# Opening of a three-layer block: modulation pieces, input and first weights moved into one queue, four piece buffers, tables issued later

**Profiler page.** The page is one execution under the profiler, slowest core; times in us unless marked ns, Lnnn a source line. Parts: engine busy times, 40 slices in busy tenths (PEclk is TensorE's granted clock), DMA queues, the critical chain, the costliest instruction groups (busy, mean ns, idle before and its releaser), DMA issues.

```text
span 1812.3 us, 28865 instructions
## 1 busy us (share of the span) xinstructions
PE 1656.3 (91%) x10394; PEld 1342.3 (74%) x10394; DVE 853.3 (47%) x1462; ACT 745.4 (41%) x1150; POOL 651.1 (36%) x375
## 2 busy tenths in 40 slices
PE   3998978868799998999999998999998999999997
PEld 3786667755476667878888887788886878888885
DVE  4618877655875552642121225566663452211125
ACT  1332333322575443623232336767673632323232
POOL 4345320002442114544444444232323544444441
PEclk9899999998899999999999998899999999999998
DMA  9522210001221122233333331122221232333331
GB/s 304 160 84 70 70 47 3 3 2 53 58 58 41 35 59 82 59 93 93 94 94 102 93 107 56 47 70 69 69 69 55 69 99 82 105 93 93 94 103 59
DMA packets 250941, 140.33 MB, mean 77 GB/s; under 512 B 10105, under 2 KB 242640, under 8 KB 250848
## 3 DMA queue, kind: packets, MB, share of 16 engines
q1 hardware_dynamic: 249008, 135.02, 25.6%
q10 hardware_dynamic: 832, 2.36, 0.3%
q0 software_dynamic: 1008, 1.66, 0.3%
HBM read 136.93 MB, written 2.10 MB: 77 GB/s over the span
## 4 chain that ended last, share of the span: by engine, by line
issue 54%; PE 17%; POOL 13%; DVE 7%; ACT 3%; DVEq 2%; DMA 2%; POOLq 1%; ACTq 0%; SPq 0%
POOL w_low L558 12%; PE bank L726 8%; PE bank L1016 2%; DVE bank L1974 2%; DMA w_ada_piece<-in_w_ada 1%; DVEq L2416 1%; PE bank L1176 1%; PE bank L1203 1%; PE bank L1175 1%; DVE tmp L1974 1%; DVE v_centred L1974 1%; PE bank L1158 1%; DVE sum_sq L1974 1%; POOL w_low_z L573 0%; DMA w_raw<-in_mlp_w 0%
## 5 line engine op out<-in xcount | busy, mean ns | idle before, releaser
L558 POOL TENSOR_TENSOR w_low<-w_raw,w_high 128x1024 fp32r<-128x1024 f32 (+2 forms) x222 | 525.9, 2370 | 1032.6 <-ACT w_high L1443 1032.3
L726 PE MATMUL bank<-act_high,w_high 128*128 128x512 f32 x992 | 397.2, 400 | 12.9 <-POOL w_low L558 10.2
L726 PE MATMUL bank<-act_high,w_low 128*128 128x512 f32 x992 | 388.1, 391 | 0.0
L726 PE MATMUL bank<-act_low,w_high 128*128 128x512 f32 x992 | 388.0, 391 | 0.0
L1443 ACT ACTIVATE w_high<-w_raw 128x1024 fp32r<-128x1024 f32 (+2 forms) x222 | 223.5, 1007 | 276.1 <-PE bank L726 255.2
L726 PEld LDWEIGHTS bank<-act_high,w_high 128*128 128x128 f32 x992 | 186.6, 188 | 67.2 <-POOL w_low L558 14.4
L726 PEld LDWEIGHTS bank<-act_high,w_low 128*128 128x128 f32 x992 | 186.6, 188 | 40.6
L726 PEld LDWEIGHTS bank<-act_low,w_high 128*128 128x128 f32 x992 | 186.7, 188 | 39.5 <-issue 2.4
L726 PE MATMUL bank<-hid_high,w_high 128*128 128x512 f32 x488 | 190.5, 390 | 4.2 <-DVE mix_out L2640 4.1
L726 PE MATMUL bank<-hid_low,w_high 128*128 128x512 f32 x488 | 190.0, 389 | 0.0
L726 PE MATMUL bank<-hid_high,w_low 128*128 128x512 f32 x488 | 189.9, 389 | 0.0
(11 more groups left out here) (538 smaller groups left out, 2827.3 us busy)
## 6 DMA issues: line engine op xcount, KB each, us to landing
w_raw<-in_mlp_w SPq DMA_DIRECT2D x128, 512.0 KB, 4.0
w_raw<-in_hgrn_w_in SPq DMA_DIRECT2D x32, 512.0 KB, 4.0
w_raw<-in_w_in SPq DMA_DIRECT2D x29, 512.0 KB, 3.9
w_ada_piece<-in_w_ada SPq DMA_DIRECT2D x6, 2048.0 KB, 13.5
w_raw<-in_w_out SPq DMA_DIRECT2D x8, 512.0 KB, 3.9
w_raw<-in_mla_w_o SPq DMA_DIRECT2D x8, 512.0 KB, 4.0
w_raw<-in_hgrn_w_o SPq DMA_DIRECT2D x8, 512.0 KB, 3.9
w_raw<-in_mla_w_in SPq DMA_DIRECT2D x6, 512.0 KB, 3.9
```

The source lines that it names most:

```text
L558: gp.tensor_tensor(WL[:, c0 % 2, 0:kt, 0:m], WR[:, c0 % 2, 0:kt, 0:m], WH[:, c0 % 2, 0:kt, 0:m].bitcast(F32), ALU.subtract).then_inc(w_lo, 1)
L726: mm = pe.matmul(bank[0:m, :], w[:, s, k, 0:m], a[:, k0 + k, :], start=(k == 0 and w is WH and a is hi), stop=(k == kt - 1 and w is WL))
```

**Starting point.**

- median of 3 runs: 1822.78 us (1819.93 to 1822.82)
- profiled execution, its own time: 1813.98 us
- its span in the profile: 1812.3 us
- TensorE matmul busy: 1656.3 us (91%)
- VectorE / ScalarE / GpSimd busy: 853.3 / 745.4 / 651.1 us
- TensorE busy in 40 to 50 us, granted clock: 5.91 us, 0.50
- TensorE busy in 50 to 60 us, granted clock: 8.69 us, 0.76
- TensorE busy in 60 to 70 us, granted clock: 9.97 us, 1.00

**Computes.**

```python
mod = jax.nn.silu(c) @ w_ada + b_ada            # c: 1 x 1024, w_ada: 1024 x 3072
shift, scale, gate = [m[:, None, :] for m in jnp.split(mod, 3, axis=-1)]
h = x * (1 + scale) + shift                     # x: 512 x 1024
p = h @ w_in                                    # in blocks of 128 columns
...
v = jnp.einsum('gts,bcsgd->bctgd', w_m, v) + ...  # w_m: causal part of w_spatial, needed after 12 blocks
```

**Modification.**

- Four piece buffers in place of two. Pieces 0 to 3 no longer wait for one another; two buffers share the space of the split activations.
- The input moves from ScalarE's queue to the sync queue, behind pieces 0 to 3, followed by the first two weight blocks. Pieces 4 and 5 follow, after a wait for the first low activation; the third weight block stands behind them.
- GpSimd issues the table loads after the low parts of the first two weight blocks (before: ahead of everything); masking `w_spatial` moves behind the low parts of the first twelve.
- TensorE sums piece 2 ahead of the input's transposes and piece 3 behind the first two transposed tiles. ScalarE evicts four transposed tiles, with the first two high parts in between, and the other four between the modulated tiles.

```diff
--- before.py
+++ after.py
@@ -88,7 +88,7 @@
         XTOK = at("x_tok", 72, [P, TT, D])
         ROWS = at("param_rows", 199, [P, 2, P])
         CSIL = at("c_act", 200, [P, 2 * KT])
-        ADA = at("w_ada_piece", 88, [P, 2, KT, T])
+        ADA = [at(f"w_ada_piece{n}", (88, 104, 40, 56)[n], [P, KT, T]) for n in range(4)]
 
         VTOK = at("v_tok", 173, [P, TT * NH, HB])
         VC = at("v_centred", 181, [P, TT * NH, HB])
@@ -295,7 +295,7 @@
         x_loaded, c_loaded, par_loaded = sem("x_loaded"), sem("c_loaded"), sem("par_loaded")
         bc_loaded = sem("bc_loaded")
         pos_loaded = sem("pos_loaded")
-        ada_loaded = [sem("ada_loaded0"), sem("ada_loaded1")]
+        ada_loaded = [sem(f"ada_loaded{n}") for n in range(4)]
         w_loaded = [sem("w_loaded0"), sem("w_loaded1")]
         w_hi, w_lo = sem("w_hi"), sem("w_lo")
         job_done = sem("job_done")
@@ -388,6 +388,7 @@
             engine.sem_inc(nm_dve, 1)
 
         SBANK = (2, 3, 7, 2)
+        X_BANK = (0, 1, 2, 3, 4, 5, 2, 3)
         PILOT = 2
         GLN, BLN = MOD[:, 0:KT], MOD[:, KT:2 * KT]
         LAT_BANK = (PB[1], PB[0], PB[4], PB[5], PB[1], PB[0])
@@ -431,12 +432,12 @@
         def _(sp):
             sp.dma_start(CSIL[:, 0:KT], c.rearrange("a (p j) -> (a p) j", j=KT)).then_inc(c_loaded, 16)
             for n in range(6):
-                if n >= 2:
-                    sp.wait_ge(ada_part, n - 1)
                 if n == 4:
+                    sp.dma_start(XTOK[:, :, :], x[0].rearrange("(t p) d -> p t d", p=P)).then_inc(x_loaded, 16)
                     for j in range(2):
                         sp.dma_start(WR[:, j, :, :], w_in_v[:, :, j * P:(j + 1) * P]).then_inc(w_loaded[j], 16)
-                sp.dma_start(ADA[:, n % 2], ada_v[:, :, n * T:(n + 1) * T]).then_inc(ada_loaded[n % 2], 16)
+                    sp.wait_ge(act_lo, 1)
+                sp.dma_start(ADA[n % 4][:, :, :], ada_v[:, :, n * T:(n + 1) * T]).then_inc(ada_loaded[n % 4], 16)
 
             def load(c0, src, r=0, kt=8, m=P):
 
@@ -539,6 +540,61 @@
                     gp.dma_start(ROWS[r:r + n, t, :], src).then_inc(par_loaded, 16)
                     n_dma += 1
                 at_row += n
...
+            low(0)
+            low(1)
             gp.dma_start(WSP[:, :, :], w_spatial.rearrange("g t s -> t g s")).then_inc(bc_loaded, 16)
             gp.dma_start(LVG[:, :], ln_v_g.rearrange("g d -> (g d)").partition_broadcast(P)).then_inc(bc_loaded, 16)
             gp.dma_start(LVB[:, :], ln_v_b.rearrange("g d -> (g d)").partition_broadcast(P)).then_inc(bc_loaded, 16)
@@ -548,66 +604,12 @@
                     .then_inc(bc_loaded, 16)
             gp.dma_start(WUA[0:64, :], w_up).then_inc(bc_loaded, 16)
             gp.dma_start(WUA[64:128, :], a_up).then_inc(bc_loaded, 16)
+            with gp.Fori(1, B0 // 2) as i:
+                for s in range(2):
+                    low(s, i * 2)
             gp.wait_ge(bc_loaded, 16 * 7)
             gp.affine_select(out=WSP[:, :, :], in_=WSP[:, :, :], compare_op=ALU.is_ge, fill=0.0, base=0,
                              pattern=[[0, NH], [-1, P]], channel_multiplier=1).then_inc(wsp_masked, 1)
...
-            with gp.Fori(0, B0 // 2) as i:
-                for s in range(2):
-                    low(s, i * 2)
             low(B0)
             low(B0 + 1)
             low(B0 + 2)
@@ -755,20 +757,20 @@
 
             modulation(0)
             modulation(1)
+            modulation(2)
             pe.wait_ge(par_loaded, 16 * sum(1 for r in rows if r[0]))
             for t in range(2):
                 mm = pe.transpose(PB[7][:, t * P:(t + 1) * P], ROWS[:, t, :], IDENT[:, :])
             mm.then_inc(par_turned, 1)
             pe.wait_ge(x_loaded, 16)
             for k in range(KT):
+                if k == 2:
+                    modulation(3)
                 if k >= 6:
-                    pe.wait_ge(x_read, k - 5)
+                    pe.wait_ge(x_read, k - 3)
                 for t in range(TT):
-                    mm = pe.transpose(PB[k % 6][:, t * P:(t + 1) * P], XTOK[:, t, k * P:(k + 1) * P], IDENT[:, :])
+                    mm = pe.transpose(PB[X_BANK[k]][:, t * P:(t + 1) * P], XTOK[:, t, k * P:(k + 1) * P], IDENT[:, :])
                 mm.then_inc(x_turned, 1)
-            modulation(2)
-            modulation(3)
-            pe.wait_ge(x_read, KT)
 
             def part(c, bank_credit, use, k0, k1, hi=AH, lo=AL):
 
@@ -1430,8 +1432,6 @@
 
         @block.scalar
         def _(act):
-            act.wait_ge(ada_loaded[0], 16)
-            act.dma_start(XTOK[:, :, :], x[0].rearrange("(t p) d -> p t d", p=P)).then_inc(x_loaded, 16)
             act.wait_ge(c_loaded, 16)
             act.activation(CSIL[:, KT:2 * KT], CSIL[:, 0:KT], ACT.Silu).then_inc(c_ready, 1)
 
@@ -1442,17 +1442,26 @@
                     act.wait_ge(job_done, c0 - 1 + r)
                 act.activation(WH[:, c0 % 2, 0:kt, 0:m], WR[:, c0 % 2, 0:kt, 0:m], ACT.Copy).then_inc(w_hi, 1)
 
-            for k in range(KT):
+            def x_evicted(k):
+
                 act.wait_ge(x_turned, k + 1)
-                act.activation(XH[:, k, :], PB[k % 6][:, :], ACT.Copy).then_inc(x_read, 1)
+                act.activation(XH[:, k, :], PB[X_BANK[k]][:, :], ACT.Copy).then_inc(x_read, 1)
+
+            x_evicted(0)
+            x_evicted(1)
             high(0)
             high(1)
+            x_evicted(2)
+            x_evicted(3)
             act.drain()
+            act.sem_inc(free["a"], 2)
             act.wait_ge(mod_ready, 1)
-            act.sem_inc(free["a"], 2)
             for k in range(KT):
+                act.drain()
                 act.activation(AH[:, k, :], XH[:, k, :], ACT.Identity, scale=MOD[:, KT + k:KT + k + 1],
                                bias=MOD[:, k:k + 1]).then_inc(act_hi, 1)
+                if k + 4 < KT:
+                    x_evicted(k + 4)
             for i in range(3 * JA):
                 if i:
                     high(A0 + i + 1)
@@ -1986,11 +1995,11 @@
 
             def weigh(n):
 
-                dve.wait_ge(ada_loaded[n % 2], 16 * (n // 2 + 1))
+                dve.wait_ge(ada_loaded[n % 4], 16 * (n // 4 + 1))
                 if n >= 2:
                     dve.wait_ge(ada_done, n - 1)
                 for j in range(KT):
-                    acc, w, cj = TMP[n % 2 * 2 + j % 2], ADA[:, n % 2, j, :], CSIL[:, KT + j:KT + j + 1]
+                    acc, w, cj = TMP[n % 2 * 2 + j % 2], ADA[n % 4][:, j, :], CSIL[:, KT + j:KT + j + 1]
                     if j < 2:
                         dve.tensor_scalar(acc[:, :], w, cj, None, MUL)
                     else:
@@ -2002,17 +2011,18 @@
 
             weigh(0)
             weigh(1)
+            weigh(2)
+            weigh(3)
             dve.wait_ge(par_turned, 1)
             dve.tensor_copy(COL[:, 0:n_rows], PB[7][:, 0:n_rows])
-            weigh(2)
-            weigh(3)
+            dve.drain()
             dve.wait_ge(ada_done, 4)
             tt(MOD[:, 0:2 * KT], PB[6][:, 0:2 * KT], col("b_ada", 0, 2 * KT), ADD)
             dve.drain()
             dve.tensor_scalar(MOD[:, KT:2 * KT], MOD[:, KT:2 * KT], 1.0, None, ADD).then_inc(mod_ready, 1)
             dve.drain()
-            dve.wait_ge(x_read, KT)
             for k in range(KT):
+                dve.wait_ge(x_read, k + 1)
                 t = TMP[4 + k % 2]
                 dve.tensor_scalar(t[:, :], XH[:, k, :], MOD[:, KT + k:KT + k + 1], MOD[:, k:k + 1], MUL, ADD)
                 dve.drain()
```

More of the change, by code:

```diff
@@ L541, in _ @@
                 at_row += n
[L542 to L553, removed]
             def low(c0, r=0, kt=8, m=P):
@@ L606, in _ @@
                              pattern=[[-1, JA * P]], channel_multiplier=HB).then_inc(sel_ready, 1)
-            with gp.Fori(0, B0 // 2) as i:
+            low(0)
+            low(1)
+            gp.dma_start(WSP[:, :, :], w_spatial.rearrange("g t s -> t g s")).then_inc(bc_loaded, 16)
+            gp.dma_start(LVG[:, :], ln_v_g.rearrange("g d -> (g d)").partition_broadcast(P)).then_inc(bc_loaded, 16)
+            gp.dma_start(LVB[:, :], ln_v_b.rearrange("g d -> (g d)").partition_broadcast(P)).then_inc(bc_loaded, 16)
+            for a in range(2):
+                gp.dma_start(BSP[a * HB:(a + 1) * HB, :, :],
+                             b_spatial.rearrange("(j a) t -> a j t", a=2)[a].partition_broadcast(HB))\
+                    .then_inc(bc_loaded, 16)
+            gp.dma_start(WUA[0:64, :], w_up).then_inc(bc_loaded, 16)
+            gp.dma_start(WUA[64:128, :], a_up).then_inc(bc_loaded, 16)
+            with gp.Fori(1, B0 // 2) as i:
                 for s in range(2):
                     low(s, i * 2)
+            gp.wait_ge(bc_loaded, 16 * 7)
+            gp.affine_select(out=WSP[:, :, :], in_=WSP[:, :, :], compare_op=ALU.is_ge, fill=0.0, base=0,
+                             pattern=[[0, NH], [-1, P]], channel_multiplier=1).then_inc(wsp_masked, 1)
             low(B0)
```

**Forecast.** The prediction took the modulation pieces to bind the first 65 us. The third block's split 0.3 us later and about 2 us for TensorE's dropped clock summed to +2 us, so 1824.8 us, range 1818.5 to 1829.

**After the run.** The kernel needs nearly the same time, 0.34% more.

The changed kernel is slower: 1823.84 us median of 20 runs, against 1819.49 us median of 20 runs of the kernel before that were made beside them; ratio 1.0034, 95% interval 1.0023 to 1.0046, that is 4 to 8 us. (Two executions of each kernel, of 2378 to 5648 us, are left out of the ratio.) The profiled execution took 1822.17 us, its span is 1820.4 us.

What follows compares the result with a forecast made beforehand.

Steps and rivals of the forecast that it cites:

- Earlier opening: Start of the kernel: with four piece buffers the first projection matmul comes at about 42 us, 9 us earlier.
- The third projection block waits for its weights and not for the eviction: Third projection: first two end near 56 us, then it needs its weight block; before, it waited only for the first's eviction.
- When the third block lands: Third weight block: 6.3 MB from 42 us, 17 us plus 2.5 latency, lands at 61.6; split ends 0.3 us later.
- The clock: TensorE before the third projection: idle some 9 us, its clock expected to drop, costing about 2 us more.
- The sum: Whole kernel: split of the third weight block 0.3 us later and about 2 us from TensorE's clock, taken as +2 us.
- keep its distances: Everything behind the third projection: claimed to keep its spacing, so the opening's +2 us reaches the end.
- the case that was given 0.3: Whole kernel: slower than the kernel before, chance 0.3; within 0.2% had 0.5, faster 0.2.
- The rival: Opening: tables finish before pieces 4 and 5, or split sooner; third block near 57, kernel 1818 us; no separate chance.

**Why the prediction was right in its direction and too small in size.**

**Main cause of the measured outcome.** The third weight block stands in the queue behind modulation pieces 4 and 5, which start only with the first low activation, and GpSimd's table loads share the DMA engines with them. It lands 21.4 us after its issue, at 64.28 us. TensorE, 9.45 us earlier at its first projection, waits 12.35 us for it and goes on at half clock, which costs another 2.63 us. Both together put the sixth projection block at 90.89 us instead of 85.20. With the third and fourth blocks issued ahead of the two pieces and all else kept, TensorE did not wait at the third block, the sixth started at 76.77 us and the kernel took 1808.14 us, 0.9951 of the kernel before. Each of the other two parts, undone alone, also took the loss away: with pieces 4 and 5 started without the wait for the low activation the sixth block started at 80.75 us and the kernel took 1812.42 us (0.9971), and with the tables issued later it started at 83.20 us and the kernel took 1815.0 us (0.9989, which can't be told from no change).

**Earlier opening: right.** The prediction put the end of the weighing near 33.5 us, the input's landing near 33.5 and the first matmul at about 42. They came at 32.85, 31.84 and 41.34. (The rows that it named for one weighing, 12.38 to 18.30, give 5.9 us and not the 5.7 that it wrote; the four took 5.66 each.)

**The third projection block waits for its weights and not for the eviction: right.** The first two blocks were forecast to be done near 56 us; it was 55.77. ScalarE had evicted the first block's output by 52.33 us and then waited 11.95 us for the third block's weights.

**When the third block lands: the term that was too small.** The sum took 6.3 MB of pieces, tables and weights at 370 GB/s, 17 us, with 2.5 us of latency, from 42 us on, and came to 61.6. The block landed at 64.28, 2.7 us later, although the pieces were issued early, at 41.23: 23.05 us where the sum has 19.5. The tables were most of the error. Their 1.57 MB stand in it with 4.2 us; with the tables issued later the block landed 7.0 us sooner, so they cost 7.0. What is left, 0.7 us, shows without them too: 15.97 us from the first piece's issue to the block, where the same sum makes 15.25. The rate explains the tables' price: in the three slices of 2.75 us from 44 us on the engines moved 260, 285 and 247 GB/s with the tables beside the pieces, and 381, 404 and 387 without. So the third block's matmuls came 3.06 us late, not 0.3.

The Trainium skill ("DMA: Bandwidth & Descriptors", section "Issuing engines are not separate DMA queues") says that DMAs issued by different engines run on the same 16 DMA engines and interleave. This case's trace agrees: moving GpSimd's table loads alone changed when a block of the sync queue landed, from 64.28 to 57.26 us.

**The clock: right, 2.63 us for the 2 that were forecast.** The prediction expected the clock to drop while TensorE stood idle. With the pause filled by matmuls that nobody reads, the third and fourth blocks took 11.18 us instead of 13.81, from the same start. The Trainium skill ("TensorE: Matmul & The Clock Gate", section "What's actually happening") describes a gate in front of the array that opens or closes by how busy the engine has been of late; the granted clock of 1.00 with the pause filled and 0.50 without it agrees.

**The sum.** 0.3 and 2, so 2 us, was forecast; 3.06 and 2.63, so 5.69, is in the trace, and 4 to 8 us in the times. That the rest of the kernel would keep its distances held up to the twelfth block: from the sixth on its matmuls took 38.26 us in both. The largest chance, 0.5, went to a time within 0.2% of the kernel before; the ratio of 1.0034 is the case that was given 0.3. That the forecast of 1824.8 us came within 1 us of the measured 1823.84 is luck: it added 2 us to a median of three, 1822.78, that lay 3.3 us above the median of twenty, while the medians differ by 4.35 us, 2.35 more than forecast; the two errors nearly cancel.

The rival, that the tables would be through in the gap ahead of the pieces and the block land near 57, did not come about: GpSimd issued the first table at 40.09 us, 1.1 us ahead of piece 4. It named the right lever, though: with the tables moved behind the fourth low part the block landed at 57.26 us and the kernel took 1815.0 us.

What stays open: the same code from the sixth block on varies by some 11 us from profile to profile. The mean granted clock of TensorE goes with the time, from 0.969 at 1811.77 us to 0.960 at 1826.33 in the 30 executions of the kernel before that stand beside the experiments; which of the two drives the other is not shown.

**What to carry to other kernels.**

A queue has to be in the order in which its data are needed. After the first two weight blocks the next need was the third block, not the gate's pieces, which TensorE sums only behind the fourth and the fifth block. When an opening is made earlier, look for the next consumer and ask whether its data moves earlier as well. Side loads that are moved out of the way land somewhere; here the tables met the one transfer that had lost its slack.

**What the runs showed of the hardware that was not expected.**

- Side loads slowed the whole stream, themselves included: from 44 to 52.25 us the sync queue's pieces moved 1.19 MB in 49.8% of the engines' time and the tables 0.99 MB in 46.7%. Worked out from these, that is 290 and 257 GB/s of the time that each held; with the tables issued later, the pieces alone moved 3.22 MB in 104% of it, 375 GB/s.
- The clock can fall after work has been taken up again: with pieces 4 and 5 started without the wait, TensorE paused 3.21 us, the third block's first three matmuls ran at full clock, and the next eight at half (0.43 us apart instead of 0.23, granted clock 0.50 from 60 to 62 us). The third and fourth blocks took 12.80 us instead of 11.18.
